# A hybrid mixer and expert block: more TensorE work in the first gap, smaller steps in the first quad, and a last quad laid out by output columns

**Trace summary.** One profiled execution on the slowest core, in us unless ns is written; L12 is line 12 of the kernel. 1 busy time (PEld: TensorE's weight loads), 2 busy tenths in 40 slices (PEclk: granted clock), 3 DMA queues, 4 the chain that ended last, 5 costly groups with the idle time before them and its releaser, 6 DMA issues.

```text
span 1620.6 us, 18545 instructions
## 1 busy us (share of the span) xinstructions
PE 1282.8 (79%) x7038; PEld 818.5 (51%) x7038; DVE 540.0 (33%) x1024; ACT 416.6 (26%) x800; POOL 37.2 (2%) x62
## 2 busy tenths in 40 slices
PE   8999999999999999999747647647648648558445
PEld 7888888887887888856214214114114115124111
DVE  5655558766767666421200200200200201101003
ACT  4544445656566555411000000000000000000001
POOL 2000001010000000000000000000000000000001
PEclk9999999999999999999978878869778879879778
DMA  9655545444434656799999999999999999999996
GB/s 334 226 193 207 190 173 208 156 156 147 149 138 150 246 188 233 295 374 431 431 430 432 429 432 432 430 432 432 430 432 432 429 433 432 430 433 431 430 428 247
DMA packets 77340, 529.14 MB, mean 327 GB/s; under 512 B 4624, under 2 KB 5344, under 8 KB 53616
## 3 DMA queue, kind: packets, MB, share of 16 engines
q1 hardware_dynamic: 76528, 524.88, 79.2%
q0 software_dynamic: 768, 3.65, 0.6%
HBM read 526.42 MB, written 2.10 MB: 326 GB/s over the span
## 4 chain that ended last, share of the span: by engine, by line
PE 58%; DMA 37%; DVE 2%; SPq 1%; issue 1%; ACT 1%; DVEq 0%; ACTq 0%
DMA arena<-in_w_up 21%; PE ps L571 13%; PE ps L573 12%; DMA arena<-in_w_down 12%; PE ps L572 12%; PE ps L903 9%; PE ps L943 5%; DMA arena<-in_w_gate 3%; SPq L476 1%; PE ps L855 1%; PE ps L867 1%; PE ps L561 0%; PE ps L834 0%; DVE split L1015 0%; PE ps L777 0%
## 5 line engine op out<-in xcount | busy, mean ns | idle before, releaser
L903 PE MATMUL ps<-arena,late 128*32 128x512 f32 x1776 | 276.6, 705 | 154.1 <-DMA arena<-in_w_up 152.8
L1015 DVE TENSOR_TENSOR split<-arena,split 128x512 fp32r<-128x512 f32 x448 | 307.1, 694 | 227.3 <-ACT split L1522 225.0
L571 PE MATMUL ps<-split 128*128 128x512 f32 x896 | 359.4, 401 | 4.8 <-DVE split L1015 2.7
L573 PE MATMUL ps<-split 128*128 128x512 f32 x896 | 351.2, 392 | 0.0
L572 PE MATMUL ps<-split 128*128 128x512 f32 x896 | 350.8, 392 | 0.0
L1522 ACT CAST split<-arena 128x512 fp32r<-128x512 f32 x448 | 274.7, 622 | 269.1 <-PE ps L573 268.2
L903 PE MATMUL ps<-late 128*32 128x512 f32 x264 | 133.0, 677 | 93.0 <-DMA arena<-in_w_gate 93.0
L903 PEld LDWEIGHTS ps<-arena,late 128*32 128x32 f32 x1776 | 70.5, 127 | 262.8 <-issue 173.7
L571 PEld LDWEIGHTS ps<-split 128*128 128x128 f32 x896 | 169.3, 189 | 39.4 <-issue 4.1
L573 PEld LDWEIGHTS ps<-split 128*128 128x128 f32 x896 | 169.2, 189 | 36.8
L572 PEld LDWEIGHTS ps<-split 128*128 128x128 f32 x896 | 169.5, 189 | 32.6
(11 more groups left out here) (259 smaller groups left out, 644.0 us busy)
## 6 DMA issues: line engine op xcount, KB each, us to landing
arena<-in_w_up SPq DMA_DIRECT2D x61, 2048.0 KB, 20.0
arena<-in_w_down SPq DMA_DIRECT2D x52, 2048.0 KB, 23.3
arena<-in_w_gate SPq DMA_DIRECT2D x48, 2048.0 KB, 21.3
arena<-in_w_in SPq DMA_DIRECT2D x39, 2048.0 KB, 7.5
late<-in_w_gate SPq DMA_DIRECT2D x15, 2048.0 KB, 13.0
arena<-in_w_out SPq DMA_DIRECT2D x8, 2048.0 KB, 7.7
late<-in_w_down SPq DMA_DIRECT2D x8, 2048.0 KB, 15.1
arena<-in_w_branch_sb SPq DMA_DIRECT2D x4, 2048.0 KB, 7.8
```

What stands on the lines that cost most here:

```text
L571: pe.matmul(o, xH[:, kc, cols], wH[b], start=start, stop=False)
L573: mm = pe.matmul(o, xH[:, kc, cols], wL[b], start=False, stop=stop)
L903: mm = pe.matmul(ps[SLOTS * e:SLOTS * e + SLOTS, up, :], xgT[:, kc, SLOTS * e:SLOTS * e + SLOTS], expert_words(it, i, e, c), start=(kc == ...
L1015: dve.tensor_tensor(wL[b], piece_of_ring(c), wH[b].bitcast(F32), ALU.subtract).then_inc(s_wl, 1)
```

**Timings so far.**

| What | us |
|---|---|
| Time, median of 3 runs (1619.38 to 1622.51) | 1621.22 |
| The profiled execution's own time | 1622.48 |
| Span in its profile | 1620.6 |
| TensorE busy in the span | 1282.8 |
| First twelve matmuls of the projection, start to start of what follows | 9.57 to 14.83 |
| Next twelve, likewise | 15.36 to 18.22 |
| End of the last dense matmul | 689.33 |
| Gather for the first quad starts | 701.02 |
| TensorE first waits for expert weights | 727.09 |
| Last up matmul of the last quad ends, first down matmul starts | 1570.35, 1581.62 |
| Last addition to the residual ends | 1609.88 |
| First store of `out` issued | 1613.84 |

**Task.**

```python
h   = rmsnorm(x, mix_norm_g)
q_sb, k_sb, v_sb, q_da, k_da, v_da, g_sb, g_da = split(h @ w_in)     # w_in: 2048 x 10240
A   = stick_breaking(q_sb, k_sb, v_sb)                               # 8 heads of 128
B   = rmsnorm(diff_attention(rope(q_da), rope(k_da), v_da, lam)) * (1 - lam_init)
x   = x + (sigmoid(g_sb) * (A @ w_branch_sb) + sigmoid(g_da) * (B @ w_branch_diff)) @ w_out
h2  = rmsnorm(x, ffn_norm_g)
grp = argmax(h2 @ w_group_router); top2 = top_k(h2 @ w_expert_router [grp], 2)
for e in top2:                                                        # 32 experts of width 512
    x += gate[e] * ((silu(h2 @ w_gate[e]) * (h2 @ w_up[e])) @ w_down[e])
out = rmsnorm(x, final_norm_g)
```

**Modification.**

- Begin: eight more 128x128 matmuls with the identity, whose results nobody reads, stand between the first transposes of x and the wait for the gain.
- Last dense piece: a semaphore tells that its first 128 rows are done, and their residual addition goes ahead of the last three matmuls.
- First quad: ScalarE copies the first four column chunks of x, which lie 16 words apart, into contiguous rows for the gather; the gather is cut finer, with one or two steps before each pair of gate chunks; VectorE takes chunks 4 to 7 in place of ScalarE.
- Last quad: all eight down chunks, not four, are laid out by output columns (two chunks for each 512 columns, each loaded in two halves of 1 MB, in runs of 2 KB), TensorE waits for each half, and the combines of a bank stand behind the down matmuls of the next one.
- End: the three sums of squares are added in one reduction, ScalarE's last square waits for one addition less, and the outputs of the first 128 rows are finished and stored in columns of 512 (six stores in place of four).

```diff
--- before.py
+++ after.py
...
@@ -306,6 +307,8 @@
     s_yn = sem("y_bank_done")
+    s_last0, s_xc = sem("last_piece_first_rows_done"), sem("first_chunks_copied")
+    s_half = [sem(f"last_chunk{n}_half_landed") for n in range(8)]
     s_yd, s_ya = sem("y_by_dve"), sem("y_by_act")
@@ -355,9 +358,9 @@
             return spare[:, n * 512:(n + 1) * 512]
-        if final and i == 5:
+        if final and i >= 4:
             at_word = (e * 2 + n // 4) * 512
-            return ring[mslot(it, 20 + n % 4)][:, at_word:at_word + 512]
+            return ring[mslot(it, 16 + 2 * (n % 4) + (i - 4))][:, at_word:at_word + 512]
         return ring[mslot(it, j)][:, n * 512:(n + 1) * 512]
@@ -472,14 +475,15 @@
                         src = w_down_q[bass.ds(q, 1), :, e, c0:c0 + 2, :].rearrange("q p c n -> p (q c n)")
-                    if not (final and i == 5):
+                    if not (final and i >= 4):
                         sp.dma_start(ring[s], src).then_inc(landed[s], 16)
...
                     slot = ring[s].rearrange("p (e c n) -> p e c n", e=QUAD, c=2)
+                    n, pair = (j - 16) // 2, j % 2
                     for c in range(2):
-                        src = w_down_q[bass.ds(q, 1), :, :, 2 + c, e * 512:(e + 1) * 512].rearrange(
+                        src = w_down_q[bass.ds(q, 1), :, :, 2 * pair + c, n * 512:(n + 1) * 512].rearrange(
                             "q p e n -> p (q e) n")
-                        sp.dma_start(slot[:, :, c, :], src).then_inc(landed[s], 16)
+                        sp.dma_start(slot[:, :, c, :], src).then_inc(s_half[j - 16] if c == 0 else landed[s], 16)
 
@@ -487,12 +491,12 @@
         load_quad(last, final=True)
-        for m in range(TB):
+        for n, (m, c0, width) in enumerate(((0, 0, 512), (0, 512, 512), (1, 0, 1024))):
             for k in range(2):
-                sp.wait_ge(s_out[k], m + 1)
-                cols = slice(k * 1024, (k + 1) * 1024)
+                sp.wait_ge(s_out[k], n + 1)
+                cols = slice(k * 1024 + c0, k * 1024 + c0 + width)
                 sp.dma_start(out_rows[:, m, cols], outS[:, m, cols]).then_inc(s_store, 16)
-        sp.wait_ge(s_store, 16 * 2 * TB)
+        sp.wait_ge(s_store, 16 * 6)
 
...
@@ -571,6 +575,8 @@
                 mm = pe.matmul(o, xH[:, kc, cols], wL[b], start=False, stop=stop)
+                if m == 0 and first_half is not None:
+                    mm.then_inc(first_half, 1)
             mm.then_inc(s_pu, 1)
@@ -593,6 +599,8 @@
         turn_x(0)
+        for _ in range(8):
+            pe.matmul(ps[:, 7, 0:P], ident, ident, start=True, stop=True)
         pe.wait_ge(s_gtT, 1)
...
@@ -848,13 +857,18 @@
 
-            def gather(b, ks=range(4)):
+            def gather(b, ks=range(4), signal=True, ahead=False):
                 for k in ks:
                     bank = 3 if b == 0 and k < 2 else 4 + b
+                    if not ahead and b == 1 and k >= 2:
+                        bank = 6
                     for m in range(TB):
-                        mm = pe.matmul(ps[:, bank, k * P:(k + 1) * P], x_chunks[:, m, 4 * b + k, :], selG[:, m, :],
+                        rows = x_chunks[:, m, 4 * b + k, :]
+                        if not ahead and b == 0:
+                            rows = x_first[k // 2][:, m, k % 2, :]
+                        mm = pe.matmul(ps[:, bank, k * P:(k + 1) * P], rows, selG[:, m, :],
                                        start=(m == 0), stop=(m == 1), skip_group_check=True)
-                if ks.stop != 2 or b == 0:
+                if signal:
                     mm.then_inc(s_gath, 1)
@@ -871,31 +885,48 @@
                 pe.wait_ge(s_ya, 1)
+                pe.wait_ge(s_xc, 1)
                 gather(0, range(0, 2))
-                keep_busy(8)
+                pe.wait_ge(s_xc, 2)
+                gather(0, range(2, 3), signal=False)
+                keep_busy(4)
 
...
                 half, up = i // 2, i % 2
-                if i == 0:
-                    pe.wait_ge(s_xd, 3 * it + 1)
+                if isinstance(it, int):
+                    if i == 0:
+                        pe.wait_ge(s_xd, 1)
+                    elif i == 2:
+                        pe.wait_ge(s_xd, 5)
+                elif i == 0:
+                    pe.wait_ge(s_xd, 3 * it + 3)
                 elif i == 2:
-                    pe.wait_ge(s_xd, 3 * it + 3)
+                    pe.wait_ge(s_xd, 3 * it + 5)
                 if isinstance(it, int) and i == 0:
...
                 for c in range(8):
-                    if isinstance(it, int) and i == 0 and c == 2:
-                        gather(0, range(2, 4))
-                        gather(1, range(0, 2))
-                    if i == 0 and c == 2:
-                        pe.wait_ge(s_xd, 3 * it + 2)
-                    if isinstance(it, int) and i == 0 and c == 4:
-                        gather(1, range(2, 4))
-                    if c == 4 and up == 0:
-                        pe.wait_ge(s_xa, 2 * it + (half + 1))
+                    if isinstance(it, int) and i == 0:
+                        if c == 2:
+                            gather(0, range(3, 4))
+                            gather(1, range(0, 1), signal=False)
+                            pe.wait_ge(s_xd, 2)
+                        if c == 4:
+                            gather(1, range(1, 2))
+                            gather(1, range(2, 3), signal=False)
+                            pe.wait_ge(s_xd, 3)
+                        if c == 6:
+                            gather(1, range(3, 4))
+                            pe.wait_ge(s_xd, 4)
+                    if not isinstance(it, int) and i == 0 and c == 2:
+                        pe.wait_ge(s_xd, 3 * it + 4)
+                    if c == 4 and i == 0 and not isinstance(it, int):
+                        pe.wait_ge(s_xa, 2 * it)
+                    if c == 4 and i == 2:
+                        pe.wait_ge(s_xa, 2 * it + 1)
                     if isinstance(it, int) and i == 0 and c in (2, 4, 6):
...
@@ -944,14 +975,14 @@
                                    start=(c == 0), stop=(c == 3))
-                    if final and c == 3:
+                    if final and c % 2 == 1:
                         if e == QUAD - 1:
                             mm.then_inc(s_used, 1)
-                    elif n == 3 and c % 2 == 1:
+                    elif not final and n == 3 and c % 2 == 1:
                         mm.then_inc(s_used, 1)
...
 
-            for c in range(2 if final else 4):
+            for c in range(0 if final else 4):
                 if c % 2 == 0:
@@ -968,11 +999,17 @@
             for n in range(4):
-                mlanded(pe, it, 20 + n, more=1)
-                down(2, n)
-                down(3, n)
-                combine(2 * n)
-                combine(2 * n + 1)
+                for c in range(4):
+                    if c % 2 == 0:
+                        pe.wait_ge(s_half[2 * n + c // 2], 16)
+                    else:
+                        mlanded(pe, it, 16 + 2 * n + c // 2)
+                    down(c, n)
+                if n > 0:
+                    combine(2 * n - 2)
+                    combine(2 * n - 1)
+            combine(6)
+            combine(7)
 
@@ -1273,9 +1310,10 @@
                                     ps[:, bank, :]).then_inc(s_2d, 1)
+        dve.wait_ge(s_last0, 1)
+        add_out(1, 1, 0)
         dve.wait_ge(s_pu, G_D + 2 * PT + AHEAD)
-        for m in range(TB):
-            add_out(1, 1, m)
+        add_out(1, 1, 1)
         dve.wait_ge(s_x2t, 7)
...
@@ -1432,6 +1471,8 @@
                 take_gathered(2, 2, 4, 4)
+                take_gathered(3, 4, 6, 5)
+                take_gathered(4, 6, 8, 6)
                 shares()
...
@@ -1459,7 +1500,7 @@
                 if final:
-                    dve.wait_ge(s_used, it * QCH + (MRING + 21 + n))
+                    dve.wait_ge(s_used, it * QCH + (MRING + 18 + 2 * n))
                 else:
@@ -1491,12 +1532,12 @@
         dve.wait_ge(s_fss, 1)
-        link(dve.tensor_tensor(ss, ssA, ssC, ALU.add))
-        link(dve.tensor_tensor(ss, ss, ssB, ALU.add))
+        link(dve.tensor_reduce(ss, cell[:, 42:48].rearrange("p (k m) -> p m k", m=TB), AX.X, ALU.add))
         rsqrt_dve(dve, link, rs, ss, 1.0 / D, H + 3)
         dve.wait_ge(s_gain, 32)
-        for m in range(TB):
-            dve.scalar_tensor_tensor(outS[:, m, 1024:], acc[:, m, 1024:], rs[:, m:m + 1], gain[:, 1024:], ALU.mult,
+        for m, c0, width in ((0, 1024, 512), (0, 1536, 512), (1, 1024, 1024)):
+            cols = slice(c0, c0 + width)
+            dve.scalar_tensor_tensor(outS[:, m, cols], acc[:, m, cols], rs[:, m:m + 1], gain[:, cols], ALU.mult,
                                      ALU.mult).then_inc(s_out[1], 1)
@@ -1703,6 +1744,8 @@
         rsqrt_act(act, link, H + 2)
+        for k in range(2):
+            act.copy(x_first[k], x_chunks[:, :, 2 * k:2 * k + 2, :]).then_inc(s_xc, 1)
         rt4 = rt.rearrange("p (a m) -> p a m", m=TB)
```

(38 more changed lines are left out.)

**Forecast.** TensorE was taken to bound the kernel before 690 us and the weight stream, at about 430 GB/s, from there on. Gains of 1.7 + 2.4 + 1.0 + 0.5 = 5.6 us gave 1615.6 us, range 1611.8 to 1619.0.

**After the run.** The kernel needs nearly the same time, 0.23% less.

The changed kernel takes 1617.12 us (median of 8 runs, 1614.47 to 1619.72), the kernel before 1621.59 us (1618.66 to 1622.57) beside it. The ratio is 0.9977, 95% interval 0.9967 to 0.9986: faster by 0.23%, some 3.7 us; the medians differ by 4.5 us.

What follows compares the result with a forecast made beforehand.

Steps and rivals of the forecast that it cites:

- Start: Ahead of the first matmuls: eight fillers in TensorE's idle gap give most of 2.4 us, 1.7 us counted as kept.
- First quad: First quad's loads: releases come 1 to 5 us earlier and fill holes of 2.6 us missing transfer, 2.4 us gained.
- End: After the last byte: 5.6 us remain, gaining 4; lower clock takes back about 2; net of slower runs, 1.0 us.
- slower form of the loads: Last quad: down chunks in 2 KB runs at 409 GB/s against 430 cost 1.0 us for 8.4 MB.
- Stores and one sum less: After the last addition: earlier stores and one sum less give 0.5 us.

**Why the prediction was right in sum and wrong at the end.**

The time (1615.6 us forecast, 1617.1 measured) and the direction came out as forecast, but one of the four terms had the wrong sign. That the sum still fits is in part luck: by the two traces the end came out 5.1 us worse than forecast, and 0.9 us more at the start, 1.7 us inside the dense part and 1.3 us in the first quad, none of them forecast, made up for most of it. The last two go with falls of TensorE's clock in the one profiled execution of the kernel before.

**Main cause of the outcome.** The weight stream, which fills the second half of the kernel, starts earlier, and the last quad gives half of that back, because its combines lag: those of a bank stand behind the down matmuls of the next bank. The last block of up matmuls starts at 1553.83 us, 7.97 us earlier than before. The last addition leads by only 3.88 us. With the combines following at once on their bank, and nothing else changed, the kernel took 1611.27 us instead of 1617.12: the lag alone costs 5.9 us, with the falls of the clock that come with it. Swapping ScalarE's late copy with the square ahead of it, with the lag kept, gave 1612.61 us.

**Start, 1.7 us forecast.** The forecast was that fillers keep TensorE's matmuls at 0.40 us over the gap and most of 2.4 us is kept. The third turn of x comes 2.57 us earlier. With the eight matmuls alone added to the kernel before, the ratio was 0.9988 (0.9979 to 0.9997), 1.9 us. The forecast also held that the dense part runs without a pause; TensorE does wait once in it, for 1.93 us near 500 us, but the lead was kept over it. The size fits; that the kernel before itself has runs that are as quick (8 of 18 at 1617.3 to 1618.9 us) was not foreseen, so how much of a typical run is the filler's stays open. The Trainium skill's page "TensorE: Matmul & The Clock Gate", in "Wait — 56ns, not 53.3ns?", gives for matmuls of 512 columns 426.7 ns from start to start at the low clock and 215.7 ns at the full one; by that page the first pieces before ran at the low clock, and this trace agrees, with 0.43 us before (13.55 to 13.98) and 0.23 us after (9.90 to 10.13). The 0.23 us are some 7% more than the page's figure for the full clock, and here the trace decides. The granted clock stands at 1.00 in both, so for the start it rests on the matmuls' own times.

**First quad, 2.4 us forecast.** The mechanism, loads that wait for the first chunks' matmuls, holds. With the old gathers and the old residual addition in an otherwise changed kernel the time was 1619.6 us, 2.5 us more. The traces split this into 0.58 us for the residual addition ahead of the last three matmuls and 1.9 us for the gathers. From the start of the gather to the last block of up matmuls it is 860.8 us before, 859.3 and 859.5 in two kernels with the old gathers, and 857.6 after. So of the 3.2 us between before and after 1.9 are the gathers': TensorE's 32 gather records fell from 7.75 to 6.33 us and its wait for gathered rows from 1.29 to 0.52. The other 1.3 go with a fall of TensorE's clock in that one execution (granted clock 0.67 from 715 to 720 us, 1.00 in the others). Contiguous rows and finer steps were not run apart.

**End, 1.0 us of gain forecast: the step that failed.** The forecast reckoned 5.6 us from the last byte to the last addition (one down group, four combines, one addition) and 2 us more for the clock. It took 11.0 us from the end of the last wait for a load. The stretch from the last block of up matmuls to the last addition went from 48.1 to 52.2 us, a loss of 4.1 us. The step counted TensorE's work and not what releases it. Measured, the down group took 1.8 us (0.9 forecast), the first pair of combines 2.84 us and the second 3.57 (1.98 each), and between them TensorE was idle for 2.08 us (nothing forecast). So the lower clock cost 3.4 us, not 2, and 2.08 us of waiting were left out. The rest of the miss, some 2 us, lies ahead of the last byte: in the kernel before, loads still move until about 1601.5 us, where the forecast had them in at about 1600, and the slower form of the loads cost somewhat more than forecast. ScalarE's copy of the fourth bank stands behind a square of the third column block, and with combines a bank behind, that square can start only after the last down group. This left TensorE idle for those 2.08 us. With the copy put ahead of the square the idle time was gone, and the last addition ended 7.4 us behind the last wait for a load. Filling the idle time with eight matmuls that nobody reads, the copy still late, brought the second pair back to 1.98 us and the last addition 1.6 us forward; that is the clock's share. The Trainium skill says on its page "TensorE: Matmul & The Clock Gate", under "Architectural detail: the array is 16× 32×32, not 1× 128×128", that ScalarE and VectorE are strictly first in, first out. This trace agrees: the bank was full at 1596.85 us, ScalarE idle, and the copy began at 1601.01, right behind the square. The down group and the first pair ran at the lower clock too (granted 0.53 from 1595 to 1597 us); in another trace of the same last quad they did not, the second pair again took 3.63 us behind the same 2.08 us of idle time, and the end took 9.4 us.

The slower form of the loads, priced at 1.0 us, cost somewhat more: the rate is 417 GB/s from 1540 to 1560 us and 408 from then on, where before it was 432, 424 from 1560 to 1580 and 408 only then. An estimate from the bytes of the last windows (226 GB/s from 1590, 346 from 1595 before), counted at 408 GB/s, puts the end of the transfers at about 1592.8 us against 1599.2; in fact the last ones trickle in until just before 1595 and just after 1601.5 us. So by the estimate some 1.5 of the 8 us of lead were gone by then, against 1.0 forecast. That is no reason to leave the layout: without the lag the stretch is 45.8 us, 2.3 less than before.

**Stores and one sum less, 0.5 us forecast.** From the last addition to the end of the span it took 10.7 us before and 10.1 us after: 0.6 us.

**What the terms leave.** Of the 4.5 us between the two profiled spans, 1.66 arise inside the dense part, where the change does nothing. There, after a wait of 1.93 us that every trace has, the kernel before had matmuls of 0.63 us until 506.50 us and the changed one had not. Three of eight traces show that fall, the kernel before and two with the filler in, so it is not the change's. With the old last quad put back into the changed kernel the profiled execution had that fall, 1.4 us in the dense part, and its end stretch was 3.7 us shorter. The median, 1615.73 us, was only 1.4 us better; whether the fall also explains this in the runs without a profile is not shown.

**What to carry to other kernels.**

Where work is moved one stage behind to overlap it, look at every in-order engine that takes part: an instruction that waits for the lagging stage now blocks all that stand behind it, and the last stage has nothing left to overlap with. At the end of a stream count releases, not work: from the last byte back, write down for each step which engine frees it and what that engine must do first. And compare stretches between two milestones of the traces, not spans, when a clock that moves by itself shifts spans by 1 to 2 us, and look at the clock inside the stretch too: the same last quad took 52.2 and 50.5 us here.

**What the runs showed of the hardware.**

- TensorE's clock falls in some executions and not in others at the same place. After the same 1.93 us of idle time near 500 us, the window from 502 to 508 us had a granted clock of 0.72, 0.77 and 0.78 in three traces and 1.00 in five, the program there being the same; the kernels' arrival at it differed by a few tenths of a microsecond or up to 3 us. In two of the three the first matmuls behind the wait still took 0.40 us, and those of 0.63 us began about 1 us later.
- The granted clock in the profile doesn't show all of it. From 9.5 to 14.8 us it stands at 1.00 in the kernel before, while the matmuls take 0.63 us, the length they have at 503.52 us, where it stands at 0.72.
- Filler matmuls can cost time when the clock is low. With only the begin changed, forty bf16 fillers ahead of the rank counts took 6.29 us instead of 4.53. What the counts read was ready at 695.70 us, and they started only at 697.29, behind the fillers. The gather began 14.5 us behind the last dense matmul instead of 11.7; slower router matmuls make up the rest. The granted clock was 0.66 from 690 to 697 us.

```profile
690.00:697.00 7.00, 6.71 (x42) 5.43 (x43) 4.45 (x36) 0.41 (x2) 0.00 (x0) 0.66 1.05 434
```

- Loads in runs of 2 KB moved 406 to 409 GB/s at a DMA share of 1.05, long runs 431 GB/s at 1.01 (1560 to 1590 us after, 1520 to 1560 before).
